# Token factors and reciprocals put on partitions by transposes, squares added in a PSUM bank, 32 products at the entry

### What is the reference?

```python
def rms_norm(x, g):
    return x * lax.rsqrt(jnp.mean(x * x, axis=-1, keepdims=True) + EPS) * g

for l in range(DEPTH):                                   # first block
    proj = rms_norm(x, g_mix[l]) @ w_in[l]
    y_a = mla_mixer(...)             # 8 heads, softmax over 512 keys
    y_b = dilated_mixer(...)         # 4 x 3 heads in bands
    y_c = neighbourhood_mixer(...)   # 8 heads in windows
    x = x + (gates of y_a @ w_pa, y_b @ w_pb, y_c @ w_pc) @ w_o[l]
    h = rms_norm(x, g_ffn[l])
    x = x + (silu(h @ w1[l]) * (h @ w3[l])) @ w2[l]
x = rms_norm(x, g_final)
for l in range(DEPTH):                                   # second block
    mod = c @ w_ada[l] + b_ada[l]
    h = layer_norm(x) * (1 + scale) + shift
    y = [attention, convolution, fourier] @ w_out[l]
    x = layer_norm(ALPHA * x + (1 + gate) * y) * ln_g[l] + ln_b[l]
```

### What does the change do?

`spread` and `reciprocals` become transposes of a tensor of 128x128 against the identity. For this the reciprocals of a block of queries are first copied by VectorE from one column for each head to 64 columns for each head (`rden` is now 128x512), with a wait of VectorE on itself between the two instructions, and two heads are turned by one transpose. The squares of x are summed in PSUM bank 7, which takes the square of the first chunk and every partial sum; the entry now adds chunk by chunk in place of the one reduction. The entry runs 32 products of a constant, before 18.

```diff
-        rden = own("rden", [P, 8])
+        rinv = own("rinv", [P, 8])
+        rden = own("rden", [P, T])
...
-        WARM = 18
+        WARM = 32
...
             def spread(vals, col, bank):
                 for blk in range(NQB):
-                    last = nc.tensor.matmul(ps[bank][:, blk * P:(blk + 1) * P],
-                                            vals[:, col + blk:col + blk + 1].to_broadcast([P, P]), ident,
-                                            start=True, stop=True)
+                    last = nc.tensor.transpose(ps[bank][:, blk * P:(blk + 1) * P],
+                                               vals[:, col + blk:col + blk + 1].to_broadcast([P, P]), ident)
...
                     pe.wait_ge(rden_ready, rd_n.next())
                     if qb >= 1:
                         pe.wait_ge(on_ready, on_0 + qb)
-                    for hh in range(n_heads):
-                        half = slice(HD * (hh % 2), HD * (hh % 2) + HD)
-                        last = nc.tensor.matmul(ps[r_bank][half, hh // 2 * P:(hh // 2 + 1) * P],
-                                                rden[:, hh:hh + 1].to_broadcast([P, HD]), ident, start=True, stop=True)
+                    for pair in range(n_heads // 2):
+                        two = slice(pair * P, (pair + 1) * P)
+                        last = nc.tensor.transpose(ps[r_bank][:, two], rden[:, two], ident)
                     last.then_inc(r_done, 1)
...
             def squared(c):
-                nc.scalar.activation(s32[:, c, :], x[:, c, :], ACT.Square).then_inc(sq_ready, 1)
+                to = ps[7][:] if c == 0 else s32[:, c, :]
+                nc.scalar.activation(to, x[:, c, :], ACT.Square).then_inc(sq_ready, 1)
...
                 if c > 0:
-                    to = sq_sum[:] if c == DC - 1 else s32[:, 0, :]
-                    added = nc.vector.tensor_tensor(to, s32[:, 0, :], s32[:, c, :], ALU.add)
+                    to = sq_sum[:] if c == DC - 1 else ps[7][:]
+                    added = nc.vector.tensor_tensor(to, ps[7][:], s32[:, c, :], ALU.add)
...
-                        nc.vector.reciprocal(rden[:, 0:n_heads], den[:, last // n_heads % 2, 0:n_heads]).then_inc(rden_ready, 1)
+                        step(nc.vector.reciprocal(rinv[:, 0:n_heads], den[:, last // n_heads % 2, 0:n_heads]))
+                        nc.vector.tensor_copy(rden[:, 0:width].rearrange("p (h e) -> p h e", e=HD),
+                                              rinv[:, 0:n_heads].unsqueeze(2).to_broadcast([P, n_heads, HD])).then_inc(rden_ready, 1)
...
-            dve.wait_ge(sq_ready, sq_n.next(DC))
-            nc.vector.tensor_reduce(sq_sum[:], s32[:].rearrange("p c t -> p t c"), AX_X, ALU.add).then_inc(sum_ready, 1)
+            for c in range(DC):
+                square(c)
```

More of the change, by code:

```diff
@@ L81 @@
 N_V2 = 48
-STEPS_1 = (2 + 3 + 2 + 1 + 2 + 6 + NQB * B_HEADS + 2 + NQB * C_HEADS + DC
+STEPS_1 = (2 + 3 + 2 + 1 + 2 + 8 + 6 + NQB * B_HEADS + 2 + NQB * C_HEADS + DC
            + 2 * (DC - 2) + 3)
```

### Where does the old version spend its time?

How to read it: one execution, slowest core, us unless ns; L and a number is a source line. 1 busy time by engine, 2 the same in 40 slices (tenths; PEclk the granted TensorE clock), 3 DMA queues, 4 the chain that set the end, 5 groups by cost and what they waited for, 6 DMA issues and landing times.

```text
span 2481.1 us, 38182 instructions
## 1 busy us (share of the span) xinstructions
PE 2437.9 (98%) x12563; PEld 1965.7 (79%) x12563; DVE 1089.3 (44%) x1741; ACT 683.4 (28%) x1330; POOL 1821.2 (73%) x2371
## 2 busy tenths in 40 slices
PE   9999999999999999999999999999999999999998
PEld 7776777888888888877687888888888887778876
DVE  5657553224312124647735223421213717573475
ACT  4445232112201013526315111210102414323251
POOL 6688667878777778768766777877878666657654
PEclk9999999999999999999999999999999899989999
DMA  4233312232333323223421322223332222112201
GB/s 156 85 120 112 135 60 83 92 96 93 94 101 93 102 91 97 93 94 112 161 85 46 92 98 95 94 96 99 93 101 96 71 91 71 35 45 91 80 35 68
DMA packets 65525, 226.57 MB, mean 91 GB/s; under 512 B 7552, under 2 KB 14208, under 8 KB 64896
## 3 DMA queue, kind: packets, MB, share of 16 engines
q1 hardware_dynamic: 63824, 221.19, 27.7%
q10 hardware_dynamic: 1584, 3.86, 0.4%
HBM read 222.93 MB, written 2.10 MB: 91 GB/s over the span
## 4 chain that ended last, share of the span: by engine, by line
PE 42%; POOL 29%; issue 21%; DMA 2%; DVE 2%; POOLq 2%; ACT 1%; SPq 0%; DVEq 0%; ACTq 0%
PE ps L644 12%; PE ps L645 12%; PE ps L646 12%; POOL wlo L508 10%; POOL whi L506 8%; POOL raw L534 3%; POOL pool_tick L505 3%; POOL ada_acc L536 3%; DMA raw<-w_abc 2%; POOL prob L550 2%; PE ps L805 1%; PE ps L770 1%; POOLq L507 1%; PE ps L1239 1%; PE ps L698 1%
## 5 line engine op out<-in xcount | busy, mean ns | idle before, releaser
L508 POOL TENSOR_TENSOR wlo<-raw,whi 128x512 fp32r<-128x512 f32 (+1 forms) x700 | 935.1, 1336 | 55.9
L644 PE MATMUL ps<-h,whi 128*128 128x512 f32 (+1 forms) x1952 | 767.0, 393 | 9.2 <-POOL wlo L508 3.8
L646 PE MATMUL ps<-h,wlo 128*128 128x512 f32 (+1 forms) x1952 | 760.8, 390 | 0.0
L645 PE MATMUL ps<-h,whi 128*128 128x512 f32 (+1 forms) x1952 | 760.3, 390 | 0.0
L505 POOL TENSOR_TENSOR pool_tick<-one 128x1 f32<-128x1 f32 x700 | 158.1, 226 | 486.4 <-PE ps L646 422.5
L644 PEld LDWEIGHTS ps<-h,whi 128*128 128x128 f32 (+1 forms) x1952 | 366.0, 187 | 89.2 <-issue 6.6
L506 POOL CAST whi<-raw 128x512 fp32r<-128x512 f32 (+1 forms) x700 | 436.6, 624 | 0.0
L646 PEld LDWEIGHTS ps<-h,wlo 128*128 128x128 f32 (+1 forms) x1952 | 365.8, 187 | 78.2
L645 PEld LDWEIGHTS ps<-h,whi 128*128 128x128 f32 (+1 forms) x1952 | 366.1, 188 | 75.5
L644 PE MATMUL ps<-y,whi 128*128 128x512 f32 x608 | 238.1, 392 | 0.2
L646 PE MATMUL ps<-y,wlo 128*128 128x512 f32 x608 | 236.6, 389 | 0.0
(11 more groups left out here) (337 smaller groups left out, 3268.8 us busy)
## 6 DMA issues: line engine op xcount, KB each, us to landing
raw<-w SPq DMA_DIRECT2D x120, 512.0 KB, 3.5
raw<-w_abc SPq DMA_DIRECT2D x68, 512.0 KB, 3.5
raw<-w_ada SPq DMA_DIRECT2D x48, 512.0 KB, 3.6
raw<-w_gate SPq DMA_DIRECT2D x48, 512.0 KB, 3.5
raw<-w_in SPq DMA_DIRECT2D x44, 512.0 KB, 3.5
raw<-w_pac SPq DMA_DIRECT2D x16, 512.0 KB, 3.6
raw<-w_o SPq DMA_DIRECT2D x16, 512.0 KB, 3.5
raw<-w_out SPq DMA_DIRECT2D x16, 512.0 KB, 3.5
```

The costliest lines, as they stand in the source:

```text
L508: pool.tensor_tensor(wlo[:, s, r], raw[:, s, r], whi[:, s, r].bitcast(F32), ALU.subtract).then_inc(made, 1)
L644: nc.tensor.matmul(out, whi[:, s, w], moving[:, c, :], start=(c == 0), stop=False)
L645: nc.tensor.matmul(out, whi[:, s, w], rest[:, c, :], start=False, stop=False)
L646: last = nc.tensor.matmul(out, wlo[:, s, w], moving[:, c, :], start=False, stop=(c == n - 1))
```

### How long did it take before?

| what | before |
|---|---|
| time, median of 3 runs | 2478.78 us |
| the profiled execution: its own time / its span | 2482.86 / 2481.1 us |
| TensorE matmul busy (PE) | 2437.9 us, 98% |
| TensorE weight load (PEld), overlaps | 1965.7 us, 79% |
| VectorE (DVE) | 1089.3 us, 44% |
| ScalarE (ACT) | 683.4 us, 28% |
| GpSimd (POOL) | 1821.2 us, 73% |
| mean granted TensorE clock | 0.991 of full |

### What was expected?

The prediction took in-order TensorE, busy for 98% of the span, as the bound, so its work and waits count nearly in full. 2478.8 - 2.2 (entry) - 5.9 (spreads) + 12 (reciprocals) gave about 2482 us, range 2470 to 2490.

### What happened to the run time?

The edit cost 0.71% of the run time.

The kernel with the change takes 2500.31 us, the median of six executions (2488.40 to 2504.19 us); the kernel before took 2479.84 us beside it (2478.59 to 2483.86 us). The ratio is 1.0071, with a 95% interval of 1.006 to 1.0081: 17.6 us slower (it is estimated over all six executions of each kernel; the two medians alone are 20.5 us apart).

What follows compares the result with a forecast made beforehand.

Steps and rivals of the forecast that it cites:

- three terms: Whole kernel: 2.2 us gained at entry and sum of squares, 5.9 us gained by spreads, 12 us lost by reciprocals.
- Entry: Before the first unit: shorter TensorE gap, clock kept up, 1 us; with the sum of squares no longer awaited, 2.2 us gained.
- Spreads: At 15 spreads: four transposes of 0.66 us replace four float32 products of 1.05 us; about 0.4 us each, 5.9 us gained.
- Reciprocals: In 16 blocks of B and A: later reciprocals, net of shorter products, lose some 0.75 us each, 12 us.
- hand-over: In B and A, ahead of the wide copy: makes the reciprocal about 0.2 us later.
- The net: Each B or A block: hand-over, copy (0.2 to 0.5 us) and GpSimd wait (about 1 us), less shorter products: 0.75 us lost.
- The other side: In B and A: copy not held by GpSimd, reciprocals even, 2472 us; faster by over 0.2% had chance 0.29.

### Why was the prediction wrong?

The forecast was 2482 us, in a range of 2470 to 2490 us; 2500.31 us was measured. It leaned to slower, which came true, but the size did not. Of its three terms two held about and one was far too small.

**Main cause.** In the mixers B and A (attentions with 4 and 8 heads, each run in four blocks of queries in each of two layers), VectorE's new wide copy of the reciprocals was held by GpSimd's running operation, up to 2.30 us where it takes 0.30 us alone; TensorE waited for it, 20.3 us in all, and its clock fell to half behind some of these waits, for 27.3 us in all, most of it in B. With the copy done by an operation that GpSimd doesn't hold (a reduction over an axis of one element, 2479.51 us), and nothing else changed, the ratio to the kernel before went from 1.0071 to 0.9992, 20 us; with the old reciprocals put back (2472.65 us) it went to 0.9966, 26 us.

- **Entry, 2.2 us expected.** The step was that 14 more products hold the clock up and that sums in PSUM end before they are wanted. Both held: the granted clock from 10 to 15 us was 1.00 instead of 0.66, and the wait of 1.15 us for the sum is gone. The first unit began 0.2 us later, though, and by the transposes of the squares (22.80 instead of 24.49 us) the entry had given 1.7 us.
- **Spreads, 5.9 us expected.** 0.60 instead of 1.05 us where one stands alone at full clock, 1.09 instead of 2.05 us for two in a row. With only the reciprocals put back the kernel is 8 us faster than before (0.9966, so 5 to 12 us by the interval); this fits the 8.1 us summed for entry and spreads, but no run separates the two, and a little less from the entry and a little more from each spread cancel in it.
- **Reciprocals, 12 us of loss expected, 26 us measured: the step that failed.** The step was that the reciprocals come later by a hand-over, a copy and a wait for GpSimd, which net of shorter products costs 0.75 us in each of 16 blocks. The mechanism was right: the copy is held by GpSimd. The delay was even priced a little too high. The 16 copies took 20.0 us where 16 that are not held (0.30 us for 256 columns, 0.45 us for 512) would take 6.0 us, so they were held 0.87 us each, against "about 1 us", and the copy started 0.03 us behind the end of the reciprocal, against a hand-over of 0.2 us; together 1.28 us later on average, against about 1.55 us. What failed is the price of the delay: 0.75 us for each block was forecast, 1.6 us was measured (26 us over 16), more than the delay itself. Three things were wrong in it.
  - The net doesn't follow from its terms: about 1.55 us later (0.2 us, 0.2 to 0.5 us and 1 us), less about 0.36 us of shorter products (0.43 us in A, up to 0.28 us in B), is 1.2 us and not 0.75 us. The prediction gives no reason for the third taken off. With 1.2 us the sum is 19 us and the time about 2490 us, the top of the range.
  - The shorter products were counted in full, and in B they gave back almost nothing. With the wide write not held, the first two blocks of B stood 11.73 us apart instead of 11.34 us with the old reciprocals: 0.39 us more beside a write of 0.42 us, though TensorE's products there had become 0.22 to 0.28 us shorter (0.66 us before, 0.44 or 0.38 us now). In B VectorE sets the pace, as the prediction itself had said. In A the distance grew only from 15.63 to 15.73 us beside a write of 0.69 us. There TensorE's products had not waited for the reciprocal before: the 0.76 us that the prediction took for a wait of TensorE is that of the weight load ahead of them.
  - The clock was left out, outside the entry. An average of 0.87 us hides that in B six of eight copies were held 1.5 to 2.0 us; TensorE then stood for 2.1 to 3.5 us at a stretch, and products behind several of these waits ran at 1.2 GHz. With the clock full, two blocks with held copies were 13.2 us apart, 1.9 us over 11.34 us (the first two of layer 2, with waits of 2.13 and 2.20 us); with half clock between them it was 14.8, 15.8 and 17.1 us, 1.6 to 3.9 us more, a part of it (in the two longest) from a multiplication on VectorE that GpSimd held for 2.07 and 2.43 us. Filling the wait with useless products kept the clock full and made the kernel 12 us faster, though its copies in B were also held 2.6 us less in all.
- **The other side.** The case that the copy isn't held was priced at 2472 us, with the reciprocals even. With a wide write that GpSimd doesn't hold, the kernel took 2479.51 us, 6 us short of even by the ratios (0.9992 and 0.9966). Some 1.6 us of that, by the block distances, came with VectorE's multiplication of the output, which was now held ahead of the third block of B in both layers: these blocks came 12.60 and 12.49 us behind the second ones, not 11.73 us.

By stage, in the profiled executions, the distance from the spreads ahead of B to the fourth block's reciprocals of B, and from there to those of A, against the kernel with the old reciprocals:

| stage | as changed | with the write that isn't held |
|---|---|---|
| B, layer 1 | +14.3 us | +2.1 us |
| A, layer 1 | +2.4 us | +1.0 us |
| B, layer 2 | +5.8 us | +2.3 us |
| A, layer 2 | +4.4 us | +1.8 us |

The two layers have the same work in B; layer 1 lost more, with 20.5 us at half clock against 3.4 us in layer 2. In A the clock fell for another 3.4 us, in layer 2. That the copies meet GpSimd's operations at other moments in each execution would explain why six executions spread over 16 us with mean clocks of 0.986 to 0.991; only one of them was traced, so this is not shown.

The shares of the hold and of the clock in the 20 us were not separated by a run of their own. The two profiled executions allow an estimate: with the held copy the span is 22.6 us longer than with the write that isn't held, at the same number of TensorE records (12373). Of these, 12.2 us are more busy time of TensorE (2440.5 and 2428.3 us) and 10.4 us more idle time. In B and A the clock was at half for 27.3 us against 3.4 us, and 24 us more at half the clock are 12 us of lost work, in line with the 12.2 us. So by this estimate about half of the 20 us is TensorE standing idle and about half its work at the lower clock.

### What carries over to other kernels?

When an operation is put between two engines, price it where it will stand: look in the trace at what the third engine does there, and whether operations of the same kind are held by it. A wait of TensorE in a stage that it nearly fills costs its own length and can cost the slower clock behind it, so look at the longest single waits and not only at the mean. Moving one operation also moves its neighbours: another operation of VectorE can then meet the third engine where it did not before. And what a shorter product gives back counts only where TensorE sets the pace of the stage.

### What did the runs show of the hardware?

- VectorE's RECIPROCAL in float32 takes 1.74 us for 128x256 and 3.34 us for 128x512, 6.25 ns for each further column; four or eight columns take 0.17 to 0.20 us. Copying narrow results wide (0.30 and 0.43 us where nothing holds the copy) is far cheaper than computing them wide.
- TENSOR_REDUCE over an axis of one element works as a broadcast copy that GpSimd doesn't hold: 0.42 us for 256 columns and 0.69 us for 512, against 0.30 and 0.43 to 0.48 us of a copy that is not held and up to 2.30 us of one that is.
- Sums with one operand in PSUM were not held either: an addition of 128x512 took 0.69 to 0.70 us at all 35 places, many of them beside an operation of GpSimd, where the same addition with both operands in SBUF took 0.68 to 1.79 us before.
- TensorE's clock fell to half behind some of its waits of 1.5 to 3.5 us (1.49 us in the kernel with the write that isn't held) and stayed full behind others of 2.13 and 2.40 us.
- Useless products on TensorE, eight for each block of B ahead of the wait for the reciprocals, made the kernel 12 us faster, with the clock full in all of B and A.
